# Two transformer blocks on one core: the second block's attention laid out as one pipeline over pairs of heads, with activation table sets named in the program

### Which function is being tuned?

```
h  = rmsnorm(x) * (1 + sc) + sh ;  p = h @ w_in            # keys, values, queries, conv parts, gates
qa, qb, ka, kb: rmsnorm per head of 64, then rope (latents only)
o_a = softmax(qa ka^T / 8) va                   # 8 heads, 2 key heads, latents + context keys
o_b = softmax([qb kb^T / 8 in a window of 128, one sink column]) vb
o_c = b_gate * conv3(c_gate * x_in)
merged = sum over a, b, c of sigmoid(gate_i) * (o_i @ w_branch_i)
x = x + gt1 * (merged @ w_out)
h2 -> router softmax over tokens, top 32 tokens of each of 16 experts
x = x + gt2 * scatter(gate * (silu(xs w_g) * (xs w_u)) @ w_d)
```

### What does the change do?

- `norm_jobs`, `gqa_heads` and the a half of `branch_jobs` become one list, `dense_jobs`. After keys, values and three a query tiles come the first scores; from then on the list goes by steps, one for each pair of heads, first branch a, then branch b (16 steps in d0, 8 in d1). A step is: two transposes, two score jobs of the next pair, a product from `beside` (front), the other two transposes, the other two scores, the values of the pair, and the rest of `beside` (back).
- `beside` spreads over the steps the b query tiles with their ss and swap jobs, gatea, the branch a products with their share of `modulate`, and gateb 0 and 1.
- The probabilities are no longer divided. Reciprocals of four row sums are taken at once (`parts`); PE spreads them over the value bank by four products with a broadcast column against the identity; DVE multiplies the values (128 x 256).
- The score scale goes into the query norm; the maximum is negated in the reduction; the window is added in place on one half of 128 columns.
- y of branches a and b lies over the queries, so the b queries are not moved. Buffers move: gates and rope scratch to the constants' free part, the product's junk to crow.
- The second block's gate is Tanh of half the argument, plus 1 in the merge; half of it goes into the modulation.
- `preload_act_table_set` names the set: natural_log_exp for most, sigmoid around sigmoids, exp_and_others from gatea 0 to the end of branch c. In b1 the first gate is stored raw and gets its Sigmoid with gate 1.

```diff
+def dense_jobs(layer):
+    out = [("kk", 0), ("kk", 1), ("ss", 0), ("vv", 0), ("ss", 1), ("vv", 1), ("swap", 0), ("qa", 0), ("swap", 1), ("khalf", 0),
+           ("ss", 2), ("qa", 1), ("khalf", 1), ("ss", 3), ("swap", 2), ("qa", 2), ("swap", 3), ("ss", 4)]
+    out += [("sa", i) for i in range(4)] + [("qa", 3), ("swap", 4), ("ss", 5)]
+    if layer == 0:
+        beside = [([], [("swap", 5)]), ([], []), ([], []),
+                  ([("qb", 0)], [("ss", 6)]),
+                  ([("qb", 1)], [("swap", 6), ("ss", 7)]),
+                  ([("qb", 2)], [("swap", 7), ("ss", 8)]),
+                  ([("qb", 3)], [("swap", 8), ("ss", 9)]),
+                  ([("gatea", 0)], [("swap", 9)])]
+        beside += [([("gatea", t + 1) if t + 1 < KT else ("gateb", 0)], [("bra", t)]) for t in range(KT)]
+    else:
+        beside = [([("qb", 0)], [("swap", 5), ("ss", 6)]),
...
+                  ([("qb", 3)], [("swap", 8), ("ss", 9), ("gatea", 0), ("swap", 9)])]
+        beside += [([("gatea", t + 1)], [("bra", t), ("gatea", t + 2) if t + 2 < KT else ("gateb", 0), ("bra", t + 1)])
+                   for t in range(0, KT, 2)]
+    beside[-1][1].append(("gateb", 1))
+    n = len(pairs(layer))
+    for step, (front, back) in enumerate(beside):
+        b, p = "ab"[step // n], step % n
+        turns = [("turn" + b, 4 * p + i) for i in range(4)]
+        ahead = [("s" + "ab"[(step + 1) // n], (4 * p + 4 + i) % (4 * n)) for i in range(4)] if step + 1 < 2 * n else []
+        out += turns[:2] + ahead[:2] + front + turns[2:] + ahead[2:] if front else turns + ahead
+        out += [("val" + b, p)] + back
     return out
...
+                        pe.wait_ge(*parts_ready.take())
+                        for qt in range(2):
+                            for j in range(2):
+                                u = 4 * (i % 2) + 2 * qt + j
+                                mm(bank[64 * j:64 * j + 64, T + qt * P:T + qt * P + P], parts[:, u:u + 1].to_broadcast([P, 64]),
+                                   ident, True, True, R.filled(job, i) if qt and j else None)
+                branch("b", 0, nt)
+                for t in range(1, KT):
+                    if t >= 2:
+                        gate("b", t, nt)
+                    branch("b", t, nt)
...
+                    bank, func = R.bank("gates", t), ACT.Sigmoid if t else ACT.Identity
...
+            logs_and_exps()
             with act.Fori(0, 2) as L:
...
+                        ins = nc.vector.tensor_reduce(top, bank[:, 0:w], AX, ALU.max, negate=True)
                         if b == "b":
...
+                            settle(ins)
+                            ins = TS(top, top, nsink[:, hd:hd + 1], None, ALU.min)
+                        ins.then_inc(*top_ready.inc())
+                    elif job in ("turna", "turnb") and i % 4 == 2:
...
+                        nc.vector.reciprocal(parts[:, us], sums[:, us]).then_inc(*parts_ready.inc())
+                    elif job in ("vala", "valb"):
...
+                        TT(y, y, R.bank(job, i)[:, T:2 * T], ALU.mult).then_inc(*R.freed(job, i))
+                    elif job == "bra":
+                        merge("a", i, nt)
+                for t in range(KT):
+                    merge("b", t, nt)
...
-                        settle(nc.vector.reciprocal(small[:, 12 + u:13 + u], small[:, 8 + u:9 + u]))
-                        TS(pr2[:, u, 0:w], pr2[:, u, 0:w], small[:, 12 + u:13 + u], None, ALU.mult).then_inc(*probs_normed.inc())
-                        settle_to(nc.vector.tensor_copy(qf2[:, :, 0:nt], qb2[:, :, 0:nt]), qb_moved)
```

More of the change, by code:

```diff
@@ new lines, in pairs @@
+def pairs(layer):
+    return [(s, p) for s in range(2 if layer == 0 else 1) for p in range(HB // 2)]
+def dense_jobs(layer):
[12 more added lines that the diff above has]
+        beside = [([("qb", 0)], [("swap", 5), ("ss", 6)]),
+                  ([("qb", 1)], [("swap", 6), ("ss", 7)]),
+                  ([("qb", 2)], [("swap", 7), ("ss", 8)]),
+                  ([("qb", 3)], [("swap", 8), ("ss", 9), ("gatea", 0), ("swap", 9)])]
[9 more added lines that the diff above has]
+        out += [("val" + b, p)] + back
+    return out
@@ L135, in branch_jobs, with unit @@
+def unit(layer, i):
+    s, p = pairs(layer)[i // 4]
+    return s, 2 * p + i % 2, i % 4 // 2
 def branch_jobs(b, phase):
@@ L152, in plan @@
         layer = int(phase[1])
-        out = [("ss1", 0)] + norm_jobs()
-        for b in "ab":
-            out += gqa_heads(layer, b) + branch_jobs(b, phase)
+        out = [("ss1", 0)] + dense_jobs(layer) + branch_jobs("b", phase)
         out += [x for t in range(4) for x in [("cc", t), ("cx", t), ("cb", t)]]
@@ L243, in constants @@
     put("sign", np.tile(np.repeat([-1.0, 1.0], 32), 2)[:, None])
[L244 to L248, removed]
+    put("window", np.concatenate([np.where(col <= row, 0.0, BIG), np.where(col >= row, 0.0, BIG)], 1))
     put("iota", np.arange(T)[None, :] * np.ones((P, 1)))
@@ L1182, in dense @@
+                q_scaled.skip(2)
+                for t in range(2, KT):
+                    gate("b", t, nt)
+                act.wait_ge(*R.evac("brb", KT - 1))
                 for t in range(4):
@@ L1187, in dense @@
                 act.wait_ge(*R.evac("cb", 3))
-                gates("c", nt)
+                for t in range(KT):
+                    gate("c", t, nt)
+                logs_and_exps()
                 act.wait_ge(*R.evac("out", KT - 1))
@@ L1469, in dense @@
                 norm("ss1", ms2[:, 0], rs2[:, 0], sq2[:, 1], 2 * T)
-                for job, i in norm_jobs():
+                settle(TS(nsink, q2(layer, "sink", 0, HB), -1.0, None, ALU.mult))
+                for job, i in dense_jobs(layer):
+                    b = job[-1]
                     if job == "ss":
```

323 lines of the change are left out of this document (148 added, 175 removed).

### Where does the old version spend its time?

One profiled execution on the slowest core, in us unless ns is written; L12 is line 12 of the kernel. 1 busy time (PEld: TensorE's weight loads), 2 busy tenths in 40 slices (PEclk: granted clock), 3 DMA queues, 4 the chain that ended last, 5 costly groups with the idle time before them and its releaser, 6 DMA issues.

```text
span 3115.3 us, 29192 instructions
## 1 busy us (share of the span) xinstructions
PE 2769.7 (89%) x11360; PEld 1699.1 (55%) x11360; DVE 1057.2 (34%) x2374; ACT 653.8 (21%) x1252; POOL 2.9 (0%) x8
## 2 busy tenths in 40 slices
PE   5899998999999889899997888988878997888787
PEld 4687887778888434344444432432546686333232
DVE  6512651531660255655251210110255623011011
ACT  2421211321210453240001111111362301000000
POOL 0000000000000000000000000000000000000000
PEclk8999999999999989889998899999989898999999
DMA  8514564605555110403323699999521463999998
GB/s 355 244 54 162 225 247 150 270 30 224 192 216 197 54 54 1 171 19 155 115 105 139 258 427 429 429 428 429 214 81 63 181 243 135 378 428 429 429 428 346
DMA packets 51499, 711.32 MB, mean 228 GB/s; under 512 B 5507, under 2 KB 7827, under 8 KB 8389
## 3 DMA queue, kind: packets, MB, share of 16 engines
q1 hardware_dynamic: 50886, 708.00, 55.3%
q0 software_dynamic: 512, 1.93, 0.2%
HBM read 708.85 MB, written 1.05 MB: 228 GB/s over the span
## 4 chain that ended last, share of the span: by engine, by line
PE 66%; DMA 21%; DVE 7%; ACT 4%; issue 3%; SPq 0%; DVEq 0%; PEldq 0%; ACTq 0%
PE bank L561 65%; DMA ring<-weights 20%; PE bank L560 2%; DVE ring L1295 1%; ACT L1032 1%; DVE work L1320 1%; DVE work L1321 1%; ACT work L1032 0%; ACT work L1033 0%; DVE X L1339 0%; DVE work L1315 0%; DVE small L1497 0%; DVE work L1514 0%; ACT h L1026 0%; DVE work L1377 0%
## 5 line engine op out<-in xcount | busy, mean ns | idle before, releaser
L561 PE MATMUL bank<-h,ring 128*128 128x256 f32 (+1 forms) x3840 | 1032.3, 429 | 54.1 <-ACT h L1039 45.7
L561 PEld LDWEIGHTS bank<-h,ring 128*128 128x128 f32 x3840 | 742.4, 194 | 327.5 <-issue 197.0
L561 PE MATMUL bank<-ring,work 128*64 128x512 f32 x3072 | 690.1, 596 | 132.6 <-DMA ring<-weights 129.9
L561 PEld LDWEIGHTS bank<-ring,work 128*64 128x64 f32 x3072 | 214.2, 137 | 581.9 <-issue 415.9
L561 PE MATMUL bank<-work,ring 128*128 128x256 f32 (+1 forms) x1728 | 452.1, 419 | 3.2 <-issue 3.2
L561 PEld LDWEIGHTS bank<-work,ring 128*128 128x128 f32 x1728 | 327.8, 190 | 116.9 <-issue 80.8
L561 PE MATMUL bank<-work 128*128 (+5 forms) x1312 | 287.2, 420 | 21.4 <-issue 5.9
L1632 DVE TENSOR_TENSOR work<-bank,work 128x512 f32<-128x512 f32 x32 | 22.1, 691 | 648.4 <-ACT work L1217 648.4
L561 PEld LDWEIGHTS bank<-work 128*128 128x128 f32 (+2 forms) x1312 | 177.9, 197 | 117.1 <-issue 76.8
L1295 DVE SCALAR_TENSOR_TENSOR ring<-ring,crow 128x1024 f32<-128x1024 f32 x192 | 228.1, 1220 | 0.3
L1339 DVE SCALAR_TENSOR_TENSOR X<-bank,mod,X 128x256 f32<-128x256 f32 x152 | 68.1, 482 | 250.1 <-PE bank L561 249.5
(11 more groups left out here) (162 smaller groups left out, 1430.7 us busy)
## 6 DMA issues: line engine op xcount, KB each, us to landing
ring<-weights SPq DMA_DIRECT2D x336, 2048.0 KB, 20.0
X<-x_cols SPq DMA_DIRECT2D x1, 1024.0 KB, 18.2
X<-x_cols POOLq DMA_DIRECT2D x1, 1024.0 KB, 19.1
out<-X SPq DMA_DIRECT2D x1, 1024.0 KB, 4.8
cst<-const SPq DMA_DIRECT2D x1, 914.0 KB, 5.0
cst<-const POOLq DMA_DIRECT2D x1, 640.0 KB, 24.5
pars<-par SPq DMA_DIRECT2D x1, 275.0 KB
work<-positions POOLq DMA_DIRECT2D x1, 128.0 KB, 7.6
```

Source lines behind the costliest of these rows:

```text
L561: nc.tensor.matmul(o, l, r, start=start, stop=stop)
```

### What were the times without the change?

| | us |
|---|---|
| median of 3 runs | 3118.06 |
| lowest, highest | 3115.67, 3124.12 |
| profiled execution, device time | 3117.14 |
| its span in the trace | 3115.3 |
| PE busy in the span | 2769.7 |
| DVE busy | 1057.2 |
| ACT busy | 653.8 |
| mean granted PE clock | 0.954 |

### Did it help?

Change in run time: -4.3%.

The changed kernel takes 2986.13 us (median of four runs, 2979.25 to 2987.87) against 3117.85 us for the kernel before on the same chip: ratio 0.957, with an interval of 0.9549 to 0.9591. That is 131.7 us less. Its sign was right; 52 us of gain were not foreseen. The profiled execution's span is 2985.9 us.

What follows compares the result with a forecast made beforehand. PE bounds the kernel, waiting or at reduced clock in the second block's dense part. Savings 107.2 - 18 - 24 - 5 + 19.2 = 79.4 us off 3117.14, plus 0.9 for the median: 3038.6 us, range 3008 to 3090.

Steps and rivals of the forecast that it cites:

- Periods of the pairs: Second block's woven stretch: stages shrink to summed periods, pairs at 8.16 us (512 keys) and 5.13 (256); 107.2 saved.
- Reciprocal products: Second block's attention: four added PE products per pair at 0.75 us, 24 pairs; 18 us lost (11.8 to 26.2).
- Small waits: Square sums wait for two ACT passes, up to 1 us for each of 20 tiles; 5 lost (0 to 20).
- a sign that it is wrong: Woven steps: the prediction is wrong if PE waits on DVE or ACT for more than 1 us a step.
- Pinned sets: b1 passes and dense phases: 15 table loads of 1.28 us leave the chain; 19.2 us saved (0 to 21.8).
- The rival that the pins don't hold: Compiler puts table loads back at loop entries or before each Exp; 19.2 us lost, 3058 us; chance 0.08.
- The wait for the second branch's weights: Ahead of branch b: PE waits 8.3 us (first layer) and 11.2 (second), plus 2.25 each; 24 lost (0 to 34).
- The rival of DVE in the way: Modulation in branch a merges delays exponentials needed by the next transposes; PE loses 55 us, 3094 us; chance 0.11.
- Half clock: Woven steps of the second block run at half clock; 358 us come on top, 3397 us; chance 0.05.

Runs made afterwards that it cites:

- the serial run: Changed kernel with consecutive scores of one head, and two scores between each two transposes also in steps with nothing beside them: 3013.9 us, ratio 0.9666.
- the second set: Changed kernel with the four products that spread the reciprocals over the value rows issued twice for each head pair: 2996.2 us, ratio 0.9612.
- the run that removes it: Changed kernel with the second block's first-branch chunks loaded in another order, so the second branch's weights use an earlier ring slot: 2964.9 us, ratio 0.9516.

### Why was the prediction wrong, point by point?

**Periods of the pairs: the step that failed.** The prediction says that global attention shows what the same work costs when nothing waits, and prices a pair at 8.16 and 5.13 us from the earlier trace rows. PE had no idle row in the longer pair, and I took a busy PE for PE's own work. The shorter pair did wait, for the division and for a copy, 0.54 us of its 5.13; the earlier trace rows has such a wait too, 0.38 us ahead of the value products. PE before, in the shorter pair:

```profile
1196.80 0.44 PE L560 MATMUL bank<-cst,work 128*128 128x128 f32 x2 [0.37 <-DVE work L1514]
...
1198.46 1.08 PE L561 MATMUL bank<-work 128*64 128x256 f32 x8 [0.17 <-ACT work L1174]
```

The alternating heads in the kernel before show that a loop over the division had the same length. In the changed kernel, where that loop is broken, the same work with serial scores takes 7.59 and 4.10: 0.57 x 16 + 1.03 x 8 = 17 us that were charged and never paid.

**Scores side by side: not in the sum at all.** The prediction took the order of the scores from the old kernel. The new one alternates heads, and puts four in a row in the plain steps; that gave 23 to 25 us more (the serial run, less its new wait). Three facts were in reach: the diff's new function that maps a score to its head; the earlier trace rows, where the value products, 16 records of 256 columns in 1.95 us, are read by the prediction itself as two halves side by side; and the start of window attention before, where four scores of two heads stand in a row and take no longer than two of one head in the earlier trace rows:

```profile
1289.82 1.99 PE L561 MATMUL bank<-work 64*128 64x512 f32 x8
```

I used the second for the reciprocal products and not for the scores. The Trainium skill (TensorE: Matmul & The Clock Gate, Part 3) says that matmuls on different row groups of the array run concurrently; the trace agrees, with 1.13 us for two scores of two heads and 1.98 for two of one.

**Reciprocal products.** Forecast 18 at 0.75 a pair. In the trace they take 0.53, that is 12.7 us, near the lower bound of 11.8: mis-sized by 5. The 10.0 us of the second set are net of a stretch at a lower clock that only the changed kernel had.

**Small waits.** Ahead of square sums and swaps 5 us were forecast, and PE's idle rows there add up to 5.0 in the two layers (0.32 + 0.74 + 0.74, and 0.32 + 2.02 + 0.86). Not forecast were the waits ahead of the value products for ACT's copy of the last transposed tile, 5.2 us in branch a's steps of the first layer and 2.9 in the second, and 2.2 in branch b's steps. Three of them are longer than 1 us (1.12, 1.48 and 1.81), which the prediction had named as a sign that it is wrong.

**Pinned sets.** The loads in the first block lay on the path, as said, but 19.9 us came of it, not 14.1. In the stretch that holds the square sums of queries and keys, up to the first transposes (588.76 to 656.01 before, 578.28 to 638.46 after), 7.1 us went for each pass where 3.85 were counted; the rest is the clock behind PE's pauses, which the run with pinned sets alone shows too. The prediction took a load's length, 1.283 us, for its whole price in ACT's chain. The length alone does not show that; three loads taken out of one chain do, which made it 3.85 us shorter. The rival that the pins don't hold is out: the trace has 19 loads instead of 94.

**The wait for the second branch's weights.** Right in place and cause, and in size: 24 forecast, 21 by the run that removes it.

**DVE and the clock.** The rival of DVE in the way did not come true: DVE is busy for 72.8 of 133.1 us in branch b's steps, and no wait of PE on it there is left in the trace. Half clock did not come true either: 1.00 in steps that hold 16 transposes a pair.

The ledger: 79.4 + 17 (prices of the pairs) + 23 to 25 (side by side) + 5 (reciprocals) + 6 (first block) + 3 (the wait for weights) - 4 (waits for copies, as the serial run has them, since its difference is net of the others) = 129 to 131, against 131.7 measured. The terms come from different runs with some 5 us of uncertainty each, so that it closes this well is partly luck. The two largest errors, the prices of the pairs and the scores side by side, are of one kind: work of a busy engine was priced as it ran in its old surroundings.

### What carries over to other kernels?

A period of a busy engine is its own cost only if nothing else in the loop has the same length; add up the records and ask what would follow if one of them were shorter. When a change reorders products, look at which rows of the array each one uses: two 512-key scores on different halves took 1.13 us here and two on the same half 1.98. And follow each weight slot to the product that frees it; that reading was exact to 3 us, and mending it gave 21 us for two lines.

### What was not expected of the hardware?

Four scores in the order head 0, head 0, head 1, head 1 take 1.99 us, as long as in alternating order (x8 records in each, starting two by two in both); only where each pair of one head stands alone does it cost 1.98 for two. ACT's loads of 1.283 us cost just that in ACT's own chain: three of them removed from one made it 3.85 us shorter (588.23 to 626.57 before, 577.76 to 612.25 after). But the pause they made on PE cost it nearly as much again: 48 records behind it took 14.4 us (641.60 to 656.01) instead of 11.2 (627.28 to 638.46). And 16 transposes took 1.9 us at a granted clock of 1.00, and 3.6 us after pauses of about 3 us in the same kind of step.
